# First stage reordered in a two-layer hybrid decoder trunk: load order of the small parameters, late loads for layer 1, and the place of the parameter work

### Which function is being tuned?

```python
def reference(x, c, ...):
    for l in range(DEPTH):                      # DEPTH = 2, x is 1 x 256 x 1024
        mod = jax.nn.silu(c) @ w_mod[l] + b_mod[l]          # 1024 -> 6 * 1024
        sh1, sc1, g1, sh2, sc2, g2 = jnp.split(mod[:, None, :], 6, axis=-1)
        h = rms_norm(x, norm_mix_g[l]) * (1.0 + sc1) + sh1
        x = x + g1 * hybrid_mixer(h, w_in[l], b_forget[l], lam_q1[l], lam_k1[l], lam_q2[l], lam_k2[l],
                                  subln_g[l], lam_init, rel_bias, w_br_a[l], w_br_b[l], w_br_c[l], w_out[l])
        h = rms_norm(x, norm_ffn_g[l]) * (1.0 + sc2) + sh2
        if l % 2 == 0:
            f = swiglu(h, w_ff_gate[l // 2], w_ff_up[l // 2], w_ff_down[l // 2])
        else:
            f = moe_swiglu(h, w_router[l // 2], w_exp_gate[l // 2], w_exp_up[l // 2], w_exp_down[l // 2])
        x = x + g2 * f
    return rms_norm(x, final_norm_g)

# in hybrid_mixer: f_logit (6 columns of w_in, the matrix "wf") drives the forgetting attention,
# rel_bias (32 x 26) gives the attention biases, lam_* give one number for each layer
lam = jnp.exp(jnp.sum(lq1 * lk1)) - jnp.exp(jnp.sum(lq2 * lk2)) + lam_init
# in moe_swiglu: the router "wr" has 8 columns
logits = (h @ w_router).astype(jnp.float32)
```

### What does the change do?

Ahead of the first stage's end, the three loads of the bias product (`rel`, `buck`, `block_sb`) get a semaphore of their own and are issued first in ScalarE's queue; TensorE's bias product waits for them alone. The forget columns of layer 1 and the router leave that list and are loaded by GpSimd's queue once the mixer of layer 0 has its normalized activations. Their splits move to the point after the transposes of the dense stage. Between the twelfth and the thirteenth modulation unit VectorE keeps only the addition that makes `vec`; the rest of `small_parameters()` follows the transposes ahead of the mixer of layer 0, on ScalarE too.

```diff
--- before.py
+++ after.py
@@ -492,7 +492,9 @@
         def sem(name):
             return ctx.enter_context(nc.semaphore(name))
 
+        bias_in_landed = sem("bias_in_landed")
         consts_landed = sem("consts_landed")
+        late_landed = sem("late_landed")
         consts_made = sem("consts_made")
         rel_cleared = sem("rel_cleared")
         ident_r_made = sem("ident_r_made")
@@ -599,7 +601,7 @@
 
             return {"gate": 3 * f - (f > 0), "up": 3 * f + (f == 0), "down": 3 * f + 4 - 2 * (f == FB - 1)}[what]
 
-        N_LOADS = 10 + 4 * DEPTH
+        N_LOADS = 5 + 4 * DEPTH
 
 
         EU = 12 * NC
@@ -797,6 +799,10 @@
                 if l == 0:
                     pool.wait_ge(h_ready, 4)
                     mod_begin(1, 0, 2)
+                    with nc.allow_non_contiguous_dma(reason="two narrow matrices"):
+                        pool.dma_start(wf[:, 1], w_in[1, :, FC:GC].rearrange("(kb p) n -> p kb n", p=P))\
+                            .then_inc(late_landed, 16)
+                        pool.dma_start(wr[:], w_router[0].rearrange("(kb p) n -> p kb n", p=P)).then_inc(late_landed, 16)
                 else:
                     pool.wait_ge(x_ready, 4)
                     mod_begin(1, 1, 3)
@@ -834,15 +840,13 @@
                         act.wait_ge(x_ready, 2 * (n - 1) + i + 1)
                     A(htok[:, i, :], x[:, i, :], ACT.Square, accum_out=stat[:, SQ + i:SQ + i + 1]).then_inc(sq_done, 1)
 
+            bias_loads = [(rel[:, 0:N_BIAS], rel_bias), (buck[:], buckets), (block_sb[:], blocked)]
             loads = [
                 (subg[:, 0, :], subln_g[0].partition_broadcast(P)),
                 (subg[:, 1, :], subln_g[1].partition_broadcast(P)),
                 (bf[:, 0, :], b_forget[0].partition_broadcast(P)),
                 (bf[:, 1, :], b_forget[1].partition_broadcast(P)),
                 (wf[:, 0], w_in[0, :, FC:GC].rearrange("(kb p) n -> p kb n", p=P)),
-                (wf[:, 1], w_in[1, :, FC:GC].rearrange("(kb p) n -> p kb n", p=P)),
-                (wr[:], w_router[0].rearrange("(kb p) n -> p kb n", p=P)),
-                (buck[:], buckets), (block_sb[:], blocked),
             ]
             loads += [(lamv[:, l, k, :], v[l].partition_broadcast(P))
                       for l in range(DEPTH) for k, v in enumerate((lam_q1, lam_k1, lam_q2, lam_k2))]
@@ -851,17 +855,11 @@
             act.wait_ge(cond_landed, 16)
             A(cs[:], cond[:], ACT.Silu).then_inc(cs_ready, 1)
             act.wait_ge(rel_cleared, 1)
-            loads.append((rel[:, 0:N_BIAS], rel_bias))
             with nc.allow_non_contiguous_dma(reason="a few small parameters"):
+                for dst, src in bias_loads:
+                    act.dma_start(dst, src).then_inc(bias_in_landed, 16)
                 for dst, src in loads:
                     act.dma_start(dst, src).then_inc(consts_landed, 16)
-            act.wait_ge(consts_landed, 16 * len(loads))
-            A(wf_hi[:], wf[:], copy).then_inc(consts_split_hi, 1)
-            A(wr_hi[:], wr[:], copy).then_inc(consts_split_hi, 1)
-            act.wait_ge(consts_made, 8)
-            A(ident_r[:], ident[:], copy).then_inc(ident_r_made, 1)
-            act.wait_ge(lam_sum, 4)
-            A(lam_s[:, :, 2:4], lam_s[:, :, 0:2], ACT.Exp).then_inc(lam_exp, 1)
             act.wait_ge(misc_read, 1)
             act.dma_start(scratch, vec[:]).then_inc(bias_rows, 16)
             squares(0)
@@ -1060,10 +1058,26 @@
                 act.wait_ge(e_used, (NE + e0) * EU)
                 A(y_hi[:], ps[:, 3:5, :].rearrange("p b n -> p (b n)"), copy).then_inc(e_yhigh, 1)
 
+            def small_parameters():
+
+                act.wait_ge(consts_landed, 16 * N_LOADS)
+                A(wf_hi[:, 0], wf[:, 0], copy).then_inc(consts_split_hi, 1)
+                act.wait_ge(consts_made, 8)
+                A(ident_r[:], ident[:], copy).then_inc(ident_r_made, 1)
+                act.wait_ge(lam_sum, 4)
+                A(lam_s[:, :, 2:4], lam_s[:, :, 0:2], ACT.Exp).then_inc(lam_exp, 1)
+
             for n, k in ((0, 0), (1, 2)):
                 if n:
                     squares(n)
                 turn_high(k)
+                if n == 0:
+                    small_parameters()
+                else:
+
+                    act.wait_ge(late_landed, 32)
+                    A(wf_hi[:, 1], wf[:, 1], copy).then_inc(consts_split_hi, 1)
+                    A(wr_hi[:], wr[:], copy).then_inc(consts_split_hi, 1)
                 if n:
                     act.dma_start(bias[:, 0:2 * A_HEADS, :], toeplitz(0, 2 * A_HEADS)).then_inc(bias_back, 16)
                 mixer(0) if n == 0 else dense()
@@ -1165,7 +1179,7 @@
                         last.then_inc(units_done, 1)
                     elif kind == "forget":
                         pe.wait_ge(misc_read, a["misc"])
-                        pe.wait_ge(consts_split_lo, 2)
+                        pe.wait_ge(consts_split_lo, 1 + 2 * l)
                         pe.wait_ge(ht_low, 4 * (3 * l + 1))
                         thin(C_HEADS, wf_hi[:, l], wf_lo[:, l]).then_inc(forget_raw, 1)
                     elif kind == "forget_turn":
@@ -1419,7 +1433,7 @@
                 scatter(e0 + n + NE + 1)
 
 
-            pe.wait_ge(consts_landed, 16 * N_LOADS)
+            pe.wait_ge(bias_in_landed, 48)
             mm(ps[0:N_BIAS + 1, 7, 0:NJ], rel[:], buck[:], start=True, stop=True).then_inc(bias_prod, 1)
             pe.wait_ge(consts_made, 8)
             for kind, unit, a, _ in plan.segments["start"][1]:
@@ -1781,17 +1795,14 @@
 
             def small_parameters():
                 dve.wait_ge(consts_landed, 16 * N_LOADS)
-                dve.wait_ge(bias_prod, 1)
-                TT(vec[:], ps[0:N_BIAS + 1, 7, 0:NJ], block_sb[:], ALU.add).then_inc(misc_read, 1)
+                dve.wait_ge(consts_split_hi, 1)
+                TT(wf_lo[:, 0], wf[:, 0], wf_hi[:, 0].bitcast(F32), ALU.subtract).then_inc(consts_split_lo, 1)
                 for l in range(DEPTH):
                     for k in range(2):
                         V.tensor_tensor_reduce(lam_junk[:], lamv[:, l, 2 * k, :], lamv[:, l, 2 * k + 1, :], 1.0, 0.0,
                                                ALU.mult, ALU.add, lam_s[:, l, k:k + 1]).then_inc(lam_sum, 1)
                         dve.wait_ge(lam_sum, 2 * l + k + 1)
                     step(TS(subg[:, l, :], subg[:, l, :], 1.0 - lam_init(l), None, ALU.mult))
-                dve.wait_ge(consts_split_hi, 2)
-                TT(wf_lo[:], wf[:], wf_hi[:].bitcast(F32), ALU.subtract).then_inc(consts_split_lo, 1)
-                TT(wr_lo[:], wr[:], wr_hi[:].bitcast(F32), ALU.subtract).then_inc(consts_split_lo, 1)
                 dve.wait_ge(lam_exp, 1)
                 for l in range(DEPTH):
                     step(TT(neg_lam[:, l:l + 1], lam_s[:, l, 3:4], lam_s[:, l, 2:3], ALU.subtract))
@@ -1804,7 +1815,9 @@
             units = first + [u for *_, ahead in ops for u in ahead]
             for u in units[:-4]:
                 use(u)
-            small_parameters()
+            dve.wait_ge(bias_in_landed, 48)
+            dve.wait_ge(bias_prod, 1)
+            TT(vec[:], ps[0:N_BIAS + 1, 7, 0:NJ], block_sb[:], ALU.add).then_inc(misc_read, 1)
             for u in units[-4:]:
                 use(u)
             norm_factor(0)
@@ -1814,10 +1827,14 @@
             dve.wait_ge(misc_read, plan.part_ready[0, 0])
             modulate(0, A1, SH1)
             turn_low(0)
+            small_parameters()
             mixer(0)
             dve.wait_ge(misc_read, plan.part_ready[0, 2])
             modulate(1, A2, SH2)
             turn_low(2)
+            dve.wait_ge(consts_split_hi, 3)
+            TT(wf_lo[:, 1], wf[:, 1], wf_hi[:, 1].bitcast(F32), ALU.subtract).then_inc(consts_split_lo, 1)
+            TT(wr_lo[:], wr[:], wr_hi[:].bitcast(F32), ALU.subtract).then_inc(consts_split_lo, 1)
             dense()
             modulate(2, A1, SH1)
             turn_low(3)
```

### What does the profiler show before the change?

The page is one execution under the profiler, slowest core; times in us unless marked ns, Lnnn a source line. Parts: engine busy times, 40 slices in busy tenths (PEclk is TensorE's granted clock), DMA queues, the critical chain, the costliest instruction groups (busy, mean ns, idle before and its releaser), DMA issues.

```text
span 2050.7 us, 30778 instructions
## 1 busy us (share of the span) xinstructions
PE 1895.6 (92%) x9990; PEld 1597.5 (78%) x9990; DVE 1552.1 (76%) x1918; ACT 1230.6 (60%) x1544; POOL 105.7 (5%) x187
## 2 busy tenths in 40 slices
PE   0889999989997989998699999999999999999996
PEld 0668987679996789876588888888888888888885
DVE  5665668565556765675779898998989999898996
ACT  1345444445553544444368787787877878787783
POOL 1044000000000340000000000000000000000000
PEclk9899999989998999999889999999999999999998
DMA  6975568546664764674479999999999999999991
GB/s 207 298 243 162 180 191 281 163 147 186 187 192 131 219 181 134 183 229 151 166 243 381 328 378 369 334 378 320 386 346 354 377 320 382 335 372 375 323 382 71
DMA packets 329360, 542.58 MB, mean 265 GB/s; under 512 B 22435, under 2 KB 142025, under 8 KB 329289
## 3 DMA queue, kind: packets, MB, share of 16 engines
q1 hardware_dynamic: 318498, 536.42, 76.1%
q10 hardware_dynamic: 10632, 5.21, 1.0%
q0 software_dynamic: 160, 0.04, 0.0%
HBM read 540.51 MB, written 1.09 MB: 264 GB/s over the span
## 4 chain that ended last, share of the span: by engine, by line
PE 83%; DVE 8%; issue 3%; POOL 2%; ACT 2%; ACTq 2%; DMA 1%; DVEq 0%; SPq 0%
PE ps L1096 25%; PE ps L1098 24%; PE ps L1097 24%; PE ps L1371 2%; ACTq L857 2%; PE ps L1244 1%; PE ps L1199 1%; DVE w_lo L1483 1%; PE ps L1351 1%; PE ps L1263 1%; DVE mod L1493 1%; POOL stat L631 1%; PE ps L1219 1%; ACT w_hi L897 1%; DVE merged L1597 1%
## 5 line engine op out<-in xcount | busy, mean ns | idle before, releaser
L1696 DVE TENSOR_TENSOR e_lo<-e_raw,e_hi 128x1024 fp32r<-128x1024 f32 x672 | 786.4, 1220 | 29.9 <-ACT e_hi L1005 13.4
L1005 ACT ACTIVATE e_hi<-e_raw 128x1024 fp32r<-128x1024 f32 x672 | 705.0, 1062 | 164.9 <-PE ps L1098 164.9
L1096 PE MATMUL ps<-e_hi,xg_hi 128*128 128x512 f32 x896 | 355.2, 396 | 1.4 <-issue 1.4
L1098 PE MATMUL ps<-e_hi,xg_lo 128*128 128x512 f32 x896 | 350.1, 391 | 0.0
L1097 PE MATMUL ps<-e_lo,xg_hi 128*128 128x512 f32 x896 | 349.8, 390 | 0.0
L1483 DVE TENSOR_TENSOR w_lo<-raw,w_hi 128x1024 fp32r<-128x1024 f32 x184 | 219.5, 1199 | 111.0 <-ACT w_hi L897 107.1
L1096 PE MATMUL ps<-ht_hi,w_hi 128*128 128x256 f32 x864 | 252.3, 292 | 9.1 <-DVE w_lo L1483 9.1
L1097 PE MATMUL ps<-ht_lo,w_hi 128*128 128x256 f32 x864 | 248.1, 287 | 0.0
L1098 PE MATMUL ps<-ht_hi,w_lo 128*128 128x256 f32 x864 | 247.9, 287 | 0.0
L897 ACT ACTIVATE w_hi<-raw 128x1024 fp32r<-128x1024 f32 x184 | 188.9, 1034 | 64.5 <-PE ps L1098 51.5
L1098 PEld LDWEIGHTS ps<-e_hi,xg_lo 128*128 128x128 f32 x896 | 168.8, 188 | 36.2
(11 more groups left out here) (212 smaller groups left out, 2383.9 us busy)
## 6 DMA issues: line engine op xcount, KB each, us to landing
e_raw<-in_w_exp_gate SPq DMA_DIRECT2D x224, 512.0 KB, 5.4
e_raw<-in_w_exp_up SPq DMA_DIRECT2D x224, 512.0 KB, 5.8
e_raw<-in_w_exp_down SPq DMA_DIRECT2D x224, 512.0 KB, 5.2
raw<-in_w_in SPq DMA_DIRECT2D x136, 512.0 KB, 5.2
raw<-in_w_mod SPq DMA_DIRECT2D x96, 512.0 KB, 5.1
raw<-in_w_ff_gate SPq DMA_DIRECT2D x22, 512.0 KB, 4.7
raw<-in_w_ff_up SPq DMA_DIRECT2D x22, 512.0 KB, 4.0
raw<-in_w_ff_down SPq DMA_DIRECT2D x22, 512.0 KB, 4.4
```

Source lines behind the costliest of these rows:

```text
L1005: A(e_hi[:, hl, :], e_raw[:, slot, :], copy).then_inc(e_high, 1)
L1096: mm(dst, lhs[0], rhs[0], start=start, stop=False)
L1098: return mm(dst, lhs[1], rhs[0], start=False, stop=stop)
L1696: TT(e_lo[:, k % HE, :], e_raw[:, k % RE, :], e_hi[:, k % HE, :].bitcast(F32), ALU.subtract)\
```

### How long did it take before?

| what | us |
|---|---|
| median of 3 runs (lowest, highest) | 2049.89 (2049.64, 2050.68) |
| the profiled execution: its own time / its span | 2052.47 / 2050.7 |
| TensorE busy in the span | 1895.6 (92%) |
| VectorE, ScalarE, GpSimd busy in the span | 1552.1, 1230.6, 105.7 |
| share of the chain that ended last: TensorE, VectorE | 83%, 8% |
| 16 modulation units on VectorE, mean of one | 1.28 |
| the partition sums on TensorE (48.77 to 55.3 us) | 6.53 |
| low parts of `wf` (both layers) and of `wr` on VectorE | 0.26 and 0.22 |
| the last low part of the transposed activations ends at | 64.5 |
| mean granted TensorE clock | 0.966 |

### What happened to the run time?

Change in run time: -0.47%.

The change made the kernel faster. The median of five runs went from 2049.89 us to 2040.61 us, 9.3 us less, and the ratio of the times is 0.9953 with a 95% interval of 0.9940 to 0.9967, which is 6.8 to 12.3 us.

What follows compares the result with a forecast made beforehand. It took a chain without overlap in the first 70 us, with VectorE held up by the small loads, as the bound. 14.1 - 0.5 - 0.5 - 2 = 11.1 us saved gave 2038.8 us, range 2034.5 to 2043.5 us.

Steps and rivals of the forecast that it cites:

- this mechanism: First stage: VectorE had done twelve modulation units at 28.3 us, but did the last four only from 43.75 to 48.6 us.
- The first missed step: End of the first stage: the last modulation unit would end at 34.5 us against 48.6 us, saving 14.1 us.
- Its opening: First 70 us: nothing overlaps; the chain runs from ScalarE's queue through small loads, VectorE and partition sums to mixer weights.
- The second missed step: Start of the mixer: the late narrow loads, 2,048 short rows on a full DMA, slow some weights; charged 2 us.
- strongest way to a slower kernel: Mixer: two thirds of 22.3 us of issue time, 14.8 us, return as weight waits; about 2051.6 us; slower had chance 0.02.
- The third: Ahead of the mixer: moved parameter work fits largely into the wait for the first w_in unit; charged 0.5 us.
- another 0.5 us: Ahead of the dense stage: the splits of the narrow matrices, by 0.26 and 0.22 us for the low parts.
- The part taken as unchanged: After the last unit: sums, modulation and the 10.28 us wait for the first w_in unit follow unchanged.
- The main term: First stage: the last modulation unit ends at 34.5 us instead of 48.6 us, saving 14.1 us.
- the three charges: Parameter work before the mixer 0.5 us, splits before the dense stage 0.5 us, late narrow loads in the mixer 2 us.

### Why was the prediction right, and where its terms were off?

**The main cause.** VectorE no longer holds the last four of 16 modulation units (128x1024 weights each, accumulated in the first stage) back for the list of 18 small loads and for the parameter work behind it (wait for the list, splits, lambda). The last unit ended at 48.6 us before and ends at 37.2 us now, 11.4 us earlier, and the whole kernel took 9.3 us less (interval 6.8 to 12.3). The forecast named this mechanism, that VectorE had finished twelve units at 28.3 us and was kept from the rest until 43.75, and gave 2038.8 us with a range of 2034.5 to 2043.5; measured were 2040.61 us. With the parameter work alone put back in its old place the kernel took 2047.2 us, with the bias loads alone put back at the end of their queue 2046.0 us: in both VectorE waited again, for a load that landed at 36.8 and 36.5 us.

**Not the relief of the DMA.** With the two narrow matrices loaded in the first stage again, and all else as changed, the last unit ended at 37.23 us instead of 37.20 and the time was 2039.2 us. The first stage loses nothing by 2,048 short rows in another queue. They do delay what stands behind them in their own queue: the router's issue took 10.95 us in the kernel before and 11.31 us here, and the last load of the list was issued at 36.65 us here and at 23.06 in the changed kernel. That does no harm here, as nothing in the first stage waits for the list any more. The Trainium skill's page "DMA: Bandwidth & Descriptors", section "Issuing engines are not separate DMA queues", says that loads issued by the scalar, sync or GpSimd engine end up on the same 16 engines and interleave. The trace fits the interleaving: a load of 40.5 KB in ScalarE's queue, behind others of its own, took 13.83 us to land while the weights of SyncE's queue were in flight. That the short rows cost those weights next to nothing is what the runs show, with 37.23 and 37.20 us.

**The first missed step: the end of the last unit.** The forecast had the last unit end at 34.5 us, from VectorE's own work (0.55 us and four times 1.28 us behind 28.3 us) and half a microsecond for late data. It ended at 37.2 us, so this term, the time saved on the first stage, was 14.1 us and measured 11.4. The number to size it stood in the profile before: in the idle stretch from 28.4 to 39.0 us the DMA moved 236 GB/s, which is 2.5 MB. At the 381 GB/s of the first half of that stretch this takes 6.6 us, so weights land until about 35 us, and one unit of 1.28 us follows: 36.3 us, an estimate that still lies 0.9 us short. In the changed kernel VectorE waits 2.50 us for the thirteenth unit while the DMA moves 388 GB/s. Among the bytes ahead of the last unit are the 1.5 MB of x and gain vector that are issued between the units: with both issued behind the sixteenth, the last unit ended at 32.7 us and the kernel took 2034.7 us. The forecast had seen that the DMA was still moving bytes, and allowed it half a microsecond. Its opening, that nothing overlaps in the first 70 us, leaves this out too: the weights were landing all that time. So the stage's limit passed from the list of small loads to the bytes ahead of the last unit.

**The second missed step: the loads that moved into the mixer.** The forecast charged 2 us for the narrow matrices that GpSimd's queue now loads at the start of the mixer, where the DMA is full. The kernel with these loads back in the first stage took 2039.2 us against 2040.6, 1.4 us less, with intervals that overlap. In the traces 0.5 us of it was there before the late loads were issued (the mixer's first weight was issued at 43.83 and 44.31 us). Another 0.9 us came between that issue and the split of the mixer's second weight: 15.7 us without the late loads, 16.6 with them. So the traces give the late loads about 0.9 us; from the times alone neither zero nor the 2 us is excluded. The forecast's strongest way to a slower kernel, in which 14.8 us of issue time of the short rows would come back as weight waits, did not come about: TensorE was busy for 20.30 of the mixer's first 23.2 us, against 20.84 before.

**The third: work moved to another place.** The forecast charged 0.5 us for the parameter work that now stands behind the transposes ahead of the mixer. VectorE's part ended at 54.88 us and ScalarE's at 54.00, and the mixer's first weights were split at 55.45 us, after a wait of 1.45 us for the DMA: it cost nothing. It charged another 0.5 us for the splits of the narrow matrices ahead of the dense stage. From the last low part to the dense stage's first product with it TensorE needed 2.14 us before (439.88 to 442.02) and 2.19 us after (427.29 to 429.48), because it has 2.07 us of clearing products there in both; the splits cost 0.05 us.

**The part taken as unchanged.** The forecast let the partition sums and the wait for the mixer's first weights follow as before. As a whole this held: from the last unit to the mixer's first product it was 20.55 us before and 20.69 after. Inside it two changes cancelled: the sums took 5.77 us instead of 6.53, and the first weight, from its issue to its split, 11.14 us instead of 10.31. That split came 14.23 us behind the first issue of the bias table's read (3,456 KB in all) before and 14.32 after, and 13.6 to 14.7 us in the four variants. This suggests that the DMA's bytes set this wait; it was not tested.

**How the errors met.** The main term was 2.7 us too large, and the three charges, 3 us together, were too large by about 2 us by the traces. Most of the two cancelled, which is luck, so the median came within 1.8 us of the forecast although no term was exact.

**What reached the end.** The last low part of the activations ended 12.4 us earlier (64.51 and 52.12 us), the mixer's first product began 11.3 us earlier (69.17 and 57.89), and a weight split of the mixer at 89.16 us before stood at 77.83, 11.3 us earlier. By the dense stage the lead was 12.6 us (439.88 and 427.29), and it was 12.6 us at the end of the two spans. The profiled execution of before was 2.6 us slower than its median, and where it lost the last 1.3 us was not looked into. The 9.3 us of the medians agree with 11.3 us within the interval, not quite with 12.6. The variants show the same passing through: the last unit ended 4.1, 5.2, 11.4 and 15.9 us earlier than before with the parameter work put back, the bias loads put last, the narrow loads put back and x and the gain vector moved behind the units, and the medians fell by 3.0, 4.2, 11.0 and 15.6 us.

### What carries over to other kernels?

A semaphore that counts a whole list of loads makes every user wait for the slowest of them; give what is needed first a semaphore and the head of the queue, and move both the load and the work that waits for the rest, since with one of the two left undone the kernel gained only 3 to 4 of some 10 us here. When a wait is to go, look what ends behind it: take the bytes that the DMA still moved in the idle stretch, divide them by the rate that it shows where it is busy throughout, and let the next limit begin there. Loads that are needed later than the last unit belong behind it, which was worth another 4 to 6 us here, until the load of x became the limit itself.

### What was not expected of the hardware?

A small load took long to land although it was not in the queue of the weights: 40.5 KB, issued last in ScalarE's queue at 22.65 us while SyncE's queue had weights in flight, landed 13.83 us later. When the same load was issued among the first, at 4.21 us, the product that needs it began at 9.29 us.

The same eight partition-sum products took 6.53 us in the kernel before, 5.77 us in the changed one and 5.07 to 5.11 us in three of the four variants (5.92 in the fourth). The granted clock reads 1.00 in the stretches of both before and after. Why they differ was not looked into.
